# Delta rule: ScalarE turns the first batch of inverses, the steps of the later batches stand at other places of VectorE's program

### What does this kernel compute?

```python
a_in = jnp.einsum("bhnid,bhnjd->bhnij", kb, k) * decay
lmat = jnp.where(strict, a_in, 0.0) + jnp.eye(CHUNK, dtype=a_in.dtype)
rhs = jnp.concatenate([v * beta[..., None], kb * jnp.exp(gc)[..., None]], axis=-1)
sol = lax.linalg.triangular_solve(lmat, rhs, left_side=True, lower=True, unit_diagonal=True)
u, w = sol[..., :dv], sol[..., dv:]
...
def step(state, xs):
    u_i, w_i, qk_i, q_i, k_i, gl = xs
    v_new = u_i - jnp.einsum("bhcd,bhde->bhce", w_i, state)
    o = jnp.einsum("bhcd,bhde->bhce", q_i, state) + jnp.einsum("bhij,bhje->bhie", qk_i, v_new)
    state = state * gl[..., None, None] + jnp.einsum("bhcd,bhce->bhde", k_i, v_new)
    return state, o
```

### Which lines change?

The last operation of ScalarE's program for the preparation's norms, in the last round, becomes the turning copy of the first batch, with a semaphore of its own. VectorE's copies stay for the other two batches. Batches 1 and 2 keep all their steps, but these are cut into five pieces per head instead of three, in heads 0 to 3 only, two of them ahead of the second state update and of the third rest. The requests that spread head 3 and heads 6 and 7 and load their tiles stand behind weight loads 27 and 33, not 28 and 34.

```diff
@@ prep_act, last round (h == NH)
                 rms(p, 1)
+                if h == NH:
+                    first_inverse_act(act)
                 act.wait_ge(rows_in[p % 2], 16 * (p // 2 + 1))
@@
+        def inverse_base(batch):
+            return 63 * batch - min(batch, 1)
+
+        def first_inverse_act(act):
+            act.wait_ge(c_inv, 62)
+            a, x = (t[batch_rows(0), :].rearrange("p (i j) -> p i j", j=32) for t in (l_blk, l_inv))
+            nc.scalar.activation(a, x.rearrange("p i j -> p j i"), ACT.Copy).then_inc(inv_turned, 1)
@@ inverse_dve
-            if j1 == 31:
+            if j1 == 31 and batch:
                 dve.wait_ge(c_inv, base + 62)
                 nc.vector.tensor_copy(a, x.rearrange("p i j -> p j i")).then_inc(c_inv, 1)
@@
-        INVERSE_B = {0: ((1, 11, 15), (1, 15, 19), (1, 19, 22)), 1: ((1, 22, 26), (1, 26, 31), (2, 0, 5)),
-                     2: ((2, 5, 8), (2, 8, 12), (2, 12, 15)), 3: ((2, 15, 18), (2, 18, 22), (2, 22, 25)),
-                     4: ((2, 25, 31), None, None)}
+        INVERSE_B = {0: ((1, 13, 14), (1, 14, 15), (1, 15, 19), (1, 19, 22), (1, 22, 25)),
+                     1: ((1, 25, 26), (1, 26, 27), (1, 27, 31), (2, 0, 5), (2, 5, 8)),
+                     2: ((2, 8, 9), (2, 9, 10), (2, 10, 13), (2, 13, 17), (2, 17, 20)),
+                     3: ((2, 20, 21), (2, 21, 22), (2, 22, 25), (2, 25, 28), (2, 28, 31))}
@@ heads_dve
             x(0)
+            inverse_dve(dve, 1, 7, 10)
             xt(0, 6)
-            inverse_dve(dve, 1, 7, 11)
+            inverse_dve(dve, 1, 10, 13)
@@
                 split_lo(dve, u0 + 21 + 2 * h, None, 0, KD)
+                if h < 4:
+                    inverse_dve(dve, *INVERSE_B[h][0])
                 state(h, 1)
                 tap_dve(dve, c, cv, 3)
                 if more:
                     xt(h + 1, 5)
+                if h < 4:
+                    inverse_dve(dve, *INVERSE_B[h][1])
                 rest(h, 2)
                 if more:
                     x(h + 1)
-                if h in INVERSE_B:
-                    inverse_dve(dve, *INVERSE_B[h][0])
+                if h < 4:
+                    inverse_dve(dve, *INVERSE_B[h][2])
                 state(h, 2)
...
                 if h < 4:
-                    inverse_dve(dve, *INVERSE_B[h][1])
+                    inverse_dve(dve, *INVERSE_B[h][3])
                 if more:
                     xt(h + 1, 6)
                     kd(h + 1)
                 if h < 4:
-                    inverse_dve(dve, *INVERSE_B[h][2])
+                    inverse_dve(dve, *INVERSE_B[h][4])
@@ load_l1
-                sp.wait_ge(c_inv, 63 * (batch + 1))
+                if batch:
+                    sp.wait_ge(c_inv, inverse_base(batch + 1))
+                else:
+                    sp.wait_ge(inv_turned, 1)
@@
+                if n == 27:
+                    spread(1, (3,))
+                    load_xt(3)
+                if n == 33:
+                    spread(2, (6, 7))
+                    load_xt(6)
                 if n in range(24, 37, 2):
                     h = (n - 24) // 2
-                    if h == 2:
-                        spread(1, (3,))
-                        load_xt(3)
-                    if h == 5:
-                        spread(2, (6, 7))
-                        load_xt(6)
```

More of the change, by code:

```diff
@@ L1592, in program @@
         g_zero, c_inv = sem("l_zero_ready"), sem("l_inverse_step")
+        inv_turned = sem("l_inverse_turned")
         s_v, s_yt, s_vn, s_sqo, s_oln, s_ors = (sem("l_" + n) for n in (
@@ L1680, in decayed_dve @@
             nc.vector.tensor_tensor(tile(QD, p), l_qn[:, :], l_eg[:, :], ALU.mult).then_inc(g_qd, 1)
+        def inverse_base(batch):
[4 more added lines that the diff above has]
+            nc.scalar.activation(a, x.rearrange("p i j -> p j i"), ACT.Copy).then_inc(inv_turned, 1)
         def inverse_dve(dve, batch, j0, j1):
-            n, rows, base = 16 * len(BATCHES[batch]), batch_rows(batch), 63 * batch
+            n, rows, base = 16 * len(BATCHES[batch]), batch_rows(batch), inverse_base(batch)
             a = l_blk[rows, :].rearrange("p (i j) -> p i j", j=32)
```

### What does the profiler show before the change?

The page is one execution under the profiler, slowest core; times in us unless marked ns, Lnnn a source line. Parts: engine busy times, 40 slices in busy tenths (PEclk is TensorE's granted clock), DMA queues, the critical chain, the costliest instruction groups (busy, mean ns, idle before and its releaser), DMA issues.

```text
span 2145.0 us, 26483 instructions
## 1 busy us (share of the span) xinstructions
PE 2087.5 (97%) x9586; PEld 1685.5 (79%) x9586; DVE 1210.1 (56%) x1663; ACT 914.8 (43%) x1300; POOL 321.7 (15%) x266
## 2 busy tenths in 40 slices
PE   6989999999999999999999999999999999999999
PEld 4768888777868888887766888888868878888887
DVE  5897755765366666226544566653354465666522
ACT  5883444544254444224564444442242354444411
POOL 0001121210112222001301122210000012222200
PEclk9999999999999999999999999999999999999999
DMA  7433222322313333222211233332222122333321
GB/s 246 112 86 95 72 79 79 108 79 79 111 56 98 98 95 113 94 90 64 65 40 50 91 96 98 98 114 95 86 69 89 59 76 92 98 98 97 115 95 66
DMA packets 86967, 195.27 MB, mean 91 GB/s; under 512 B 20096, under 2 KB 44896, under 8 KB 86880
## 3 DMA queue, kind: packets, MB, share of 16 engines
q1 hardware_dynamic: 86880, 194.09, 29.0%
HBM read 184.57 MB, written 9.49 MB: 90 GB/s over the span
## 4 chain that ended last, share of the span: by engine, by line
PE 90%; DVE 4%; ACT 3%; issue 1%; DMA 1%; POOL 0%; SPq 0%; ACTq 0%; DVEq 0%
PE acc L257 23%; PE acc L259 22%; PE acc L258 22%; PE bank L1748 1%; PE bank L1249 1%; PE bank L233 1%; PE bank L235 1%; PE bank L234 1%; PE acc L2661 1%; PE acc L2660 1%; PE acc L2659 1%; PE bank L2026 1%; DVE wlo L195 1%; PE bank L257 1%; PE bank L258 1%
## 5 line engine op out<-in xcount | busy, mean ns | idle before, releaser
L257 PE MATMUL acc<-HH,whi 128*128 128x512 f32 x1600 | 646.5, 404 | 7.8 <-DVE wlo L195 4.3
L259 PE MATMUL acc<-HH,wlo 128*128 128x512 f32 x1600 | 627.0, 392 | 0.0
L258 PE MATMUL acc<-HL,whi 128*128 128x512 f32 x1600 | 626.4, 392 | 0.0
L189 ACT ACTIVATE whi<-raw 128x1024 fp32r<-128x1024 f32 (+1 forms) x293 | 324.0, 1107 | 563.1 <-PE acc L259 533.2
L195 DVE TENSOR_TENSOR wlo<-raw,whi 128x1024 fp32r<-128x1024 f32 (+1 forms) x293 | 401.8, 1372 | 279.3 <-ACT whi L189 279.3
L257 PEld LDWEIGHTS acc<-HH,whi 128*128 128x128 f32 x1600 | 302.8, 189 | 76.4 <-DVE wlo L195 10.9
L258 PEld LDWEIGHTS acc<-HL,whi 128*128 128x128 f32 x1600 | 303.0, 189 | 64.0 <-issue 5.0
L259 PEld LDWEIGHTS acc<-HH,wlo 128*128 128x128 f32 x1600 | 302.3, 189 | 64.8
L257 PE MATMUL acc<-FH,whi 128*128 128x512 f32 x528 | 205.8, 390 | 0.0
L259 PE MATMUL acc<-FH,wlo 128*128 128x512 f32 x528 | 205.4, 389 | 0.0
L258 PE MATMUL acc<-FL,whi 128*128 128x512 f32 x528 | 205.4, 389 | 0.0
(11 more groups left out here) (396 smaller groups left out, 2635.0 us busy)
## 6 DMA issues: line engine op xcount, KB each, us to landing
raw<-w SPq DMA_DIRECT2D x257, 512.0 KB, 3.5
raw<-w SPq DMA_DIRECT2D x48, 704.0 KB, 4.1
X<-x SPq DMA_DIRECT2D x4, 512.0 KB, 5.5
x_dram<-small SPq DMA_DIRECT2D x8, 256.0 KB, 4.4
xt_dram<-small SPq DMA_DIRECT2D x8, 256.0 KB, 3.7
cum_rows<-cum_dram SPq DMA_DIRECT2D x8, 256.0 KB, 5.3
a_dram<-l_am SPq DMA_DIRECT2D x8, 256.0 KB, 5.4
l_xt<-xt_dram SPq DMA_DIRECT2D x8, 256.0 KB, 3.5
```

The lines of the kernel that those rows point to most:

```text
L189: nc.scalar.activation(hi[:, 0:kt * P], raw[u % RAW][:, 0:kt * P], ACT.Copy).then_inc(w_hi_ready, 1)
L257: nc.tensor.matmul(a[:, :], wh, tile(hi, k), start=start and k == 0, stop=False)
L258: nc.tensor.matmul(a[:, :], wh, tile(lo, k), start=False, stop=False)
L259: last = nc.tensor.matmul(a[:, :], wl, tile(hi, k), start=False, stop=stop and k == kt - 1)
```

### How long did it take before?

| quantity | value |
|---|---|
| time of the runs | 2143.45 us (2136.85 to 2144.29) |
| the profiled execution: time, span | 2146.77 us, 2145.0 us |
| TensorE matmul busy | 2087.5 us (97%) |
| VectorE busy | 1210.1 us (56%) |
| ScalarE busy | 914.8 us (43%) |
| GpSimd busy | 321.7 us (15%) |
| share of the chain that ended last | PE 90%, DVE 4%, ACT 3%, issue 1%, DMA 1% |

### What happened to the run time?

The edit saved 0.6% of the run time.

The changed kernel takes 2130.08 us (median of 7 runs, 2126.31 to 2132.77) against 2143.45 us (7 runs): 13.4 us less, a ratio of 0.994 with a 95% interval of 0.9929 to 0.9952. The profiled execution took 2129.74 us, with a span of 2127.9 us.

What follows compares the result with a forecast made beforehand. TensorE, busy for 97% of the span, was taken to bound the kernel, so only its waits count. Net gain 8.2 - 1.5 - 0.7 = 6 us gave 2137.5 us, 2131 to 2143.5 in 8 of 10 cases.

Steps and rivals of the forecast that it cites:

- the late tiles: At level products of heads 3 and 6: 3.5 us idle, 2.7 us low clock and 2.0 us idle saved, together 8.2.
- the sign of the turn: Before the heads, ScalarE's copy of the first batch delays the gate's silu, lengthening TensorE's wait by about 1.5 us.
- the clock was counted at one place: Behind head 3's wait, in 230 to 240 us, the clock granted was 0.73: about 2.7 us lost, counted as gain.
- small waits: In heads 2 and 3, denser VectorE work may cost 0.7 us of small waits.

### Why was the prediction wrong?

**The main cause.** The change takes 6.0 us of idle time from TensorE in the delta-rule heads (12.4 to 6.4 us of waits) and, with these waits, about as much time at the lower clock (15.9 to 9.4 us lost per run by the mean granted clock). The largest part is at two places where a level product stood still for a tile of inverses that came late: the piece of head 2, in which head 3's level product begins, fell from 27.48 to 21.05 us and that of head 5, in which head 6's begins, from 23.30 to 21.04. The forecast of 2137.5 us was faster, as it came out, but by 6 us where 13.4 were measured (ratio 0.994, 0.9929 to 0.9952). With the late tiles mended and VectorE still turning the first batch the ratio was 0.9965 (0.9954 to 0.9977), so the tiles are worth about 7.5 us; the turn on ScalarE, counted as a loss of 1.5 us, brought about 5.3 us more. The sign of that term, and the clock behind it that was put at nothing, are the steps that failed.

**Right: the late tiles.** The prediction put 3.5 us of idle time and 2.7 us of low clock at head 3, and 2.0 us at head 6, 8.2 us in all. The traces give 6.43 + 2.26 = 8.69 us. Counted from the preparation's last sum of squares, batch 1 was requested 9.75 us earlier, where its steps were estimated to end 5 us earlier. It takes both parts of the change. With the steps alone moved, batch 1 was finished at 216.2 but its store was requested only at 219.90, behind a weight load, and TensorE still waited 0.94 us there and 2.52 us at head 6 (2140.01 us). With the requests alone moved, the store followed VectorE's copy at once but the copy began only at 220.73, and head 3's wait stayed at 3.53 us (2138.48 us). With both, and VectorE still turning the first batch, both waits were gone and the kernel took 2135.70 us.

**Wrong: the sign of the turn.** The prediction held that TensorE's first unit of the heads waits for ScalarE's silu of the gate, which the turn on ScalarE delays, and put +1.5 us on it. The profile does name that silu as the releaser of the wait of 3.3 us, but two candidates ended 0.03 us apart. The timeline of the kernel before, VectorE's weight split and ScalarE's silu, then TensorE's weight load and matmul:

```profile
160.04 1.22 DVE L195 TENSOR_TENSOR wlo<-raw,whi 128x1024 fp32r<-128x1024 f32 x1
...
160.71 0.58 ACT L1802 ACTIVATE l_z<-acc 128x512 f32<-128x512 f32 x1
...
161.31 0.29 PEld L257 LDWEIGHTS acc<-HH,whi 128*128 128x128 f32 x1 [3.74 <-DVE wlo L195]
161.32 0.80 PE L257 MATMUL acc<-HH,whi 128*128 128x512 f32 x1 [3.32 <-ACT l_z L1802]
```

The split ended at 161.26, the silu at 161.29. The weight load beside it is put down to the split, and the program agrees: the unit waits for its own split and for the accumulator two units back, not for the gate's, which lies one unit back. After the change they part:

```profile
154.15 2.05 ACT L1693 ACTIVATE l_blk<-small 48x1024 f32<-48x1024 f32 x1 [0.28 <-DVE small L1711]
...
156.26 1.22 DVE L195 TENSOR_TENSOR wlo<-raw,whi 128x1024 fp32r<-128x1024 f32 x1
157.53 0.50 PE L257 MATMUL acc<-HH,whi 128*128 128x512 f32 x1 [2.20 <-DVE wlo L195]
...
160.40 0.58 ACT L1815 ACTIVATE l_z<-acc 128x512 f32<-128x512 f32 x1
```

TensorE starts 2.9 us before the silu begins. So the copy of 1.12 us stood on the path on VectorE, in front of the split, and ScalarE had slack for it. It had slack even though its copy took 2.05 us, where the prediction had ScalarE about as fast as VectorE. Giving ScalarE the turn cut the wait from 3.3 to 2.2 us, in the changed kernel and also in the kernel before with the turn alone. Keeping VectorE busy for 0.87 us at the old place with copies that nobody reads, with the turn left on ScalarE, brought it back to 3.11 us; that kernel took 2133.51 us, between the changed kernel and the one in which VectorE turns.

**Wrong: the clock was counted at one place.** The prediction counted the 2.7 us lost behind head 3 and put the other dips at nothing. In the kernel before the clock also stood at 0.53 and 0.79 in 160 to 170 and at 0.66 in 180 to 185. After the change only the first of these dips is left, at 0.69 and 0.97 in 156 to 166. Most of what the turn on ScalarE is worth is clock: with the tiles mended and VectorE turning, the runs lost 14.9 us to the lower clock on average, with ScalarE turning 9.4. The dip at 180 came in the traces of three of the four kernels in which VectorE turns the first batch (0.66 in 180 to 185 before). With the turn on ScalarE it was absent in the changed kernel and with the turn alone; it came back at 0.83 in 175 to 185 when VectorE was kept busy, but also, at 0.50 in 175 to 180, in the execution with the late request for heads 6 and 7, where ScalarE turned. So the turn does not rule it out. A wait costs more than its idle time here: with the request for heads 6 and 7 put back behind weight load 34, one wait of 2.99 us cost 4.78 us in the trace, and the kernel took 2134.89 us. The Trainium skill (TensorE: Matmul & The Clock Gate, What's actually happening) says that the clock is set by how busy the array has lately been, by a monitor that does not start anew with the kernel; these traces agree as far as the clock falls behind waits, and not behind each: it stayed at 1.00 behind one wait of 3.61 us. That the monitor does not start anew, no run here shows.

**Partly right: small waits.** The prediction allowed 0.7 us for VectorE's denser program. Head 0's first values do wait 1.20 us instead of 0.52 for the tile update, but heads 1 and 4 gain 0.22 and 0.63 us. In head 4 the last six steps and the copy of batch 2 stood before a state update, and TensorE waited for it; after the change head 4 has no steps. What head 1 gained is not explained.

```profile
286.82 0.49 PE L2083 MATMUL bank<-l_small,l_kn 128*128 128x128 f32 x2 [0.37 <-DVE l_small L1921]
```

**What stays open.** With the turn alone the first wait was 1.1 us shorter and the time the same (ratio 1.0003, 0.9993 to 1.0012), with 18.5 us lost to the lower clock on average against 15.9; on top of the other two parts it was worth 0.25% by the two ratios (0.9965 and 0.994). The place where the clock fell moved between heads 3 and 6 from one kernel to another, perhaps with the pattern of the waits that are left. With one trace of each kernel, where a single part of the change gains or loses clock cannot be told apart from the chance of an execution. Why the turn is worth about 5 us with the late tiles mended and nothing without is therefore open.

### What carries over to other kernels?

Where the profile names a releaser, look for a second instruction that ended within some hundredths of a microsecond, and at what the program waits for: here the named one was a bystander, and the sign of a term hung on it. Work that feeds a transfer has two deadlines, the engine that makes it and the place of its request in a queue in order: head 3's wait went only when both moved, while moving the steps alone left 0.94 us of it and moving the requests alone 3.53 us. On an engine whose clock falls behind waits, price a wait by the whole piece with and without it, not by its idle time: with the request for heads 6 and 7 put back alone, a wait of 2.99 us cost 4.78 us.

### What was not expected of the hardware?

ScalarE's turning copy of 48x1024, which reads with a stride of 32 elements, took 2.05 us, against 1.12 us for the same copy on VectorE and 1.05 us for ScalarE's copy of 128x1024 in order.

A subtraction on VectorE took 1.33 instead of 0.37 us while GpSimd multiplied a mask. Of the timeline after the change, VectorE and GpSimd:

```profile
173.04 0.37 DVE L1708 TENSOR_TENSOR l_tmp<-l_blk,small 48x207 f32<-48x207 f32 x1
173.44 1.33 DVE L1711 TENSOR_TENSOR small<-small,l_tmp 48x207 f32<-48x207 f32 x1
...
173.21 1.33 POOL L2014 TENSOR_TENSOR l_m<-l_am,cst 128x512 f32<-128x512 f32 x1 [4.01 <-PE bank L1761]
```

The subtraction ended 0.23 us after GpSimd did; the multiplication of the same size ahead of it took 0.37 us, and so did a subtraction of this size at 197.08. The Trainium skill (SBUF — State Buffer, Who interferes with whom) says that a VectorE instruction with two inputs in SBUF contends with a GpSimd instruction that reads SBUF; the trace agrees. The three steps stand ahead of head 0's tile update, so the 0.96 us lost here are the likely reason why its first values wait 0.68 us longer; no run took the mask away.
